# Output projections that end tile by tile over three or four slots, with tile 0 turned before tile 1's last slot

## The edit

The last three slots (four at the second junction) are done for tile 0 and then for tile 1. Tile 0's rows are turned before tile 1's last slot, `begin` no longer turns them, and the warm-up products change: those before and after tile 0's turn go, five are left at the second junction, and 17 instead of 6 stand before tile 1's turn at the fifth. VectorE takes the halves of tile 0, then those of tile 1, with a weight split between the halves of tile 1 or ahead of them. ScalarE's squares of the second junction follow that order.

```diff
-        O_FULL = {1: 0, 2: 1, 3: 2, 4: 4, 5: 7}
+        O_FULL = {1: 0, 2: 2, 3: 4, 4: 6, 5: 9}
...
-        BUSY = {2: (8, 4, L_IN[0] + 2), 3: (0, 5, FFN_IN + 2), 4: (0, 12, L_IN[1] + 2), 5: (0, 12, None)}
+        EV_TAIL, OD_TAIL, FFN_TAIL = 3, 4, 3
...
+            def out_tail(i, s, order, first, second, ready):
+
+                end = len(order) - 1
+                for t, slots in enumerate((first, second)):
+                    for n in slots:
+                        pe.wait_ge(lo_done, s + n + 1)
+                        if t == 1 and n == end:
+                            for b in range(2):
+                                turn_rows_of(i, 0, b)
+                        mm = out_mm(s, order, n, t, ready(n) if t == 0 else None)
                         if t == 1:
                             mm.then_inc(used, 1)
-                        elif each or n > n0:
+                        elif n == ends(order, order[n][1]):
                             mm.then_inc(o_full, 1)
...
             def begin(i, first, second=None):
 
                 every, low, high = range(KD), range(4), range(4, KD)
-                early, late, s = BUSY.get(i, (0, 0, None))
-                if early:
-                    keep_busy_before(early, s)
-                for b in range(2):
-                    turn_rows_of(i, 0, b)
-                if late and s is not None:
-                    keep_busy_before(late, s)
-                elif late:
-                    keep_busy(late, 2, G_ALL)
                 if second:
                     first(0, every)
+                    if i == 2:
+                        keep_busy_before(5, L_IN[0] + 2)
                     second(0, low)
                     turn_rows_of(i, 1, 0)
                     second(0, high)
                     turn_rows_of(i, 1, 1)
                 else:
                     first(0, every)
-                    keep_busy(6, 2, G_ALL)
+                    keep_busy(17, 2, G_ALL)
                     for b in range(2):
                         turn_rows_of(i, 1, b)
                 first(1, every)
...
-            out_pair(OD_OUT, OUT_ODD, False)
+            pe.wait_ge(r_lo, 8)
+            tail = range(8 - OD_TAIL, 8)
+            out_tail(2, OD_OUT, OUT_ODD, tail, tail, lambda n: None)
...
-                tiles = [(t, n) for t in range(NT) for n in range(2)]
-                for c in range(FT // 2 - 2):
...
-                for t, n in tiles:
-                    for c in (FT // 2 - 2, FT // 2 - 1):
-                        mm = down(c, t, n)
-                        if (t, n) == tiles[-1]:
-                            mm.then_inc(used, 1)
-                    if (t, n) != tiles[-1]:
-                        mm.then_inc(o_full, 1)
+                for n in range(2):
+                    for c in tail:
+                        pe.wait_ge(lo_done, s0 + FT + c + 1)
+                        mm = down(c, 0, n)
+                    mm.then_inc(o_full, 1)
+                for n in range(2):
+                    mm = down(tail[0], 1, n)
+                mm.then_inc(used, 1)
+                for c in tail[1:]:
+                    mm = down(c, 1, 0)
+                mm.then_inc(o_full, 1)
+                for b in range(2):
+                    turn_rows_of(4, 0, b)
+                for c in tail[1:]:
+                    down(c, 1, 1).then_inc(used, 1)
...
-                out_pair(L_WO[l], OUT_L, True, (s_lo, 2 * l + 1))
+                out_tail(3 + 2 * l, L_WO[l], OUT_L, (2, 3), (1, 2, 3), lambda n: (s_lo, 2 * l + 1) if n == 2 else None)
...
-            for t, b in ((0, 0), (1, 0), (0, 1)):
-                squares_of(t, b)
+            for b in range(2):
+                squares_of(0, b)
+            for n in (4, 5):
+                ahead(OD_OUT + n)
+            squares_of(1, 0)
             hi_x(2, 0)
+            ahead(OD_OUT + 6)
             squares_of(1, 1)
-            ahead(OD_OUT + 6)
             hi_x(2, 1)
...
                 ahead(EV_OUT + 4)
                 dve.wait_ge(odd_gain_in, 16)
-                dve.wait_ge(used, EV_OUT + 6)
-                for t in range(NT):
-                    joined(1, t, 0, 1.0)
-                ahead(EV_OUT + 5)
-                dve.wait_ge(o_full, O_FULL[1] + 1)
-                joined(1, 0, 1, 1.0)
+                for b in range(2):
+                    dve.wait_ge(o_full, O_FULL[1] + b + 1)
+                    joined(1, 0, b, 1.0)
                 ready(1, 0)
                 finish(1, 0)
+                dve.wait_ge(used, EV_OUT + 6)
+                joined(1, 1, 0, 1.0)
+                low_part(1, 0)
+                ahead(EV_OUT + 5)
                 dve.wait_ge(used, EV_OUT + 8)
-                own(plus(1, 1))
-                low_half(1, 0, 0)
-                own.sync()
-                summed(1, 1, 1)
+                joined(1, 1, 1, 1.0)
                 ready(1, 1)
-                low_half(1, 0, 1)
                 finish(1, 1)
                 low_part(1, 1)
...
                 ready(2, 0)
                 centre(2, 0)
+                finish(2, 0)
+                dve.wait_ge(used, OD_OUT + 6)
+                plus(1, 0).then_inc(added, 1)
+                ahead(OD_OUT + 4)
+                low_half(2, 0, 0)
+                times_gain(1, 0)
                 summed(2, 1, 0)
-                finish(2, 0)
+                low_half(2, 0, 1)
                 dve.wait_ge(used, OD_OUT + 8)
                 plus(1, 1).then_inc(added, 1)
-                low_part(2, 0)
+                ahead(OD_OUT + 5)
                 times_gain(1, 1)
                 summed(2, 1, 1)
...
                 half(1, 0)
-                if i == 3:
-                    low_half(i, 0, 0)
+                if i != 5:
+                    low_part(i, 0)
+                ahead(mid)
                 half(1, 1)
-                if i == 3:
-                    low_half(i, 0, 1)
                 ready(i, 1)
-                if i == 4:
-                    low_part(i, 0)
```

More of the change, by code:

```diff
@@ L663, in out_slot @@
                 mm.then_inc(used, 1)
-            def out_pair(s, order, each, rows_ready=None):
-                n0 = len(order) - 2
-                pe.wait_ge(lo_done, s + len(order))
-                for t in range(NT):
-                    for n in (n0, n0 + 1):
-                        mm = out_mm(s, order, n, t, rows_ready if t == 0 and n == n0 else None)
+            def out_tail(i, s, order, first, second, ready):
[7 more added lines that the diff above has]
+                        mm = out_mm(s, order, n, t, ready(n) if t == 0 else None)
                         if t == 1:
                             mm.then_inc(used, 1)
-                        elif each or n > n0:
+                        elif n == ends(order, order[n][1]):
                             mm.then_inc(o_full, 1)
@@ L954, in _ @@
             gates_and_out(11)
[L955 to L958, removed]
+            pe.wait_ge(y_split, 2 * OUT_EVEN[4][0] + 2)
+            out_slot(EV_OUT, OUT_EVEN, 4)
+            pe.wait_ge(y_split, 8)
+            tail = range(8 - EV_TAIL, 8)
+            out_tail(1, EV_OUT, OUT_EVEN, tail, tail, lambda n: None)
             begin(1, wide_part(1, OD_V, 0), wide_part(1, OD_V, 1))
@@ L1000, in _ @@
             pe.wait_ge(r_norm, RH)
-            for n in range(6):
+            for n in range(8 - OD_TAIL):
                 if n == 3:
@@ L1032, in feed_forward @@
                 tiles = [(t, n) for t in range(NT) for n in range(2)]
-                for c in range(FT // 2 - 2):
+                tail = range(FT // 2 - FFN_TAIL, FT // 2)
+                for c in range(FT // 2 - FFN_TAIL):
                     pe.wait_ge(lo_done, s0 + FT + c + 1)
@@ L1038, in feed_forward @@
                     mm.then_inc(used, 1)
-                pe.wait_ge(lo_done, s0 + FT + FT // 2)
                 pe.wait_ge(y_split, Y_FFN + FT)
-                for t, n in tiles:
-                    for c in (FT // 2 - 2, FT // 2 - 1):
-                        mm = down(c, t, n)
-                        if (t, n) == tiles[-1]:
-                            mm.then_inc(used, 1)
-                    if (t, n) != tiles[-1]:
-                        mm.then_inc(o_full, 1)
+                for n in range(2):
[13 more added lines that the diff above has]
+                    down(c, 1, 1).then_inc(used, 1)
             for l in range(DEPTH):
@@ L1110, in between @@
                             pe.wait_ge(pt_done[h], A_L[l] + 9)
-                        out_slot(L_WO[l], OUT_L, 1)
+                        pe.wait_ge(lo_done, L_WO[l] + 2)
+                        out_mm(L_WO[l], OUT_L, 1, 0)
                 pe.wait_ge(gates_done, l + 1)
                 attention(pairs_sparse(l), A_L[l], lambda g: (s_out, 4 * l + g + 1), between, l)
-                out_pair(L_WO[l], OUT_L, True, (s_lo, 2 * l + 1))
+                out_tail(3 + 2 * l, L_WO[l], OUT_L, (2, 3), (1, 2, 3), lambda n: (s_lo, 2 * l + 1) if n == 2 else None)
                 if l == 0:
@@ L1483, in squares_of @@
```

(30 more changed lines are left out.)

## The program it belongs to

```python
def second_block(x, ...):
    h = layer_norm(x, ln_in_g, ln_in_b)
    for l in range(DEPTH):
        m = hybrid_mixer(h, w_in[l], ..., w_o[l])        # ends with [attention, conv] @ w_o
        h = layer_norm(ALPHA * h + m, ln1_g[l], ln1_b[l])
        if l % 2 == 0:
            f = swiglu(h, ffn_wg[l // 2], ffn_wu[l // 2], ffn_wd[l // 2])
        else:
            f = moe_swiglu(h, moe_router[l // 2], ...)
        h = layer_norm(ALPHA * h + f, ln2_g[l], ln2_b[l])
    return h
```

## Where the time went without the edit

| | before |
|---|---|
| median of 3 runs | 1381.17 us (1379.94 to 1381.62) |
| span of the profiled execution, which is the time it took in the profile | 1380.5 us |
| TensorE matmul busy | 1350.9 us (98%) |
| weight loads of TensorE | 1181.4 us (86%) |
| VectorE busy | 974.7 us (71%) |
| ScalarE busy | 766.5 us (56%) |
| mean granted TensorE clock | 0.995 |

### Its profile

How to read it: one execution, slowest core, us unless ns; L and a number is a source line. 1 busy time by engine, 2 the same in 40 slices (tenths; PEclk the granted TensorE clock), 3 DMA queues, 4 the chain that set the end, 5 groups by cost and what they waited for, 6 DMA issues and landing times.

```text
span 1380.5 us, 21606 instructions
## 1 busy us (share of the span) xinstructions
PE 1350.9 (98%) x8554; PEld 1181.4 (86%) x8554; DVE 974.7 (71%) x1359; ACT 766.5 (56%) x932; POOL 104.7 (8%) x116
## 2 busy tenths in 40 slices
PE   7999999999999999999999999999999999999995
PEld 7998888878977888889999889888888888888884
DVE  6466476564867577766444466868898898898887
ACT  5565488334334338634433327743777677677673
POOL 1000031100002120002322010001000000000000
PEclk9999999999999999999999999999999999999998
DMA  7653443446543635435555545542989989999986
GB/s 282 228 184 123 151 144 134 156 166 226 188 147 145 236 133 202 165 123 182 204 183 180 197 155 192 199 173 100 367 320 348 335 328 348 338 329 357 334 330 244
DMA packets 44422, 306.33 MB, mean 222 GB/s; under 512 B 4960, under 2 KB 5216, under 8 KB 8752
## 3 DMA queue, kind: packets, MB, share of 16 engines
q1 hardware_dynamic: 42048, 296.22, 58.7%
q0 software_dynamic: 2288, 8.91, 1.9%
HBM read 304.07 MB, written 1.05 MB: 221 GB/s over the span
## 4 chain that ended last, share of the span: by engine, by line
PE 83%; DVE 7%; DMA 4%; ACT 3%; issue 2%; POOL 1%; SPq 0%; DVEq 0%; ACTq 0%
PE g_ps L604 18%; PE g_ps L606 18%; PE g_ps L605 17%; PE a_ps L604 6%; PE a_ps L606 6%; PE a_ps L605 6%; PE a_ps L609 5%; DMA raw<-w_dram 4%; PE a_ps L613 3%; PE o_ps L609 3%; DVE w_lo L1684 2%; ACT w_hi L1295 2%; POOL tiny L509 0%; DMA arena<-xT_dram 0%; DVE tiny L1727 0%
## 5 line engine op out<-in xcount | busy, mean ns | idle before, releaser
L1684 DVE TENSOR_TENSOR w_lo<-raw,w_hi 128x2048 fp32r<-128x2048 f32 x238 | 547.5, 2305 | 198.6 <-ACT w_hi L1295 196.3
L1295 ACT ACTIVATE w_hi<-raw 128x2048 fp32r<-128x2048 f32 x238 | 455.6, 1915 | 257.3 <-PE g_ps L606 92.6
L604 PE MATMUL g_ps<-x_hi,w_hi 128*128 128x256 f32 x880 | 252.1, 286 | 0.2 <-DVE w_lo L1684 0.2
L605 PE MATMUL g_ps<-x_lo,w_hi 128*128 128x256 f32 x880 | 249.3, 283 | 0.0
L606 PE MATMUL g_ps<-x_hi,w_lo 128*128 128x256 f32 x880 | 249.2, 283 | 0.0
L604 PE MATMUL g_ps<-w_hi,x_hi 128*128 128x512 f32 (+1 forms) x552 | 208.3, 377 | 3.0 <-DVE x_lo L1776 2.4
L606 PE MATMUL g_ps<-w_hi,x_lo 128*128 128x512 f32 (+1 forms) x552 | 203.5, 369 | 0.0
L605 PE MATMUL g_ps<-w_lo,x_hi 128*128 128x512 f32 (+1 forms) x552 | 203.2, 368 | 0.0
L604 PEld LDWEIGHTS g_ps<-x_hi,w_hi 128*128 128x128 f32 x880 | 169.1, 192 | 4.6 <-issue 4.1
L605 PEld LDWEIGHTS g_ps<-x_lo,w_hi 128*128 128x128 f32 x880 | 169.2, 192 | 0.0
L606 PEld LDWEIGHTS g_ps<-x_hi,w_lo 128*128 128x128 f32 x880 | 169.1, 192 | 0.0
(11 more groups left out here) (335 smaller groups left out, 1975.5 us busy)
## 6 DMA issues: line engine op xcount, KB each, us to landing
raw<-w_dram SPq DMA_DIRECT2D x277, 1024.0 KB, 4.9
arena<-rows_dram POOLq DMA_DIRECT2D x3, 1024.0 KB, 5.3
raw<-w_dram SPq DMA_DIRECT2D x4, 512.0 KB, 7.6
arena<-xT_dram SPq DMA_DIRECT2D x2, 512.0 KB, 5.3
x<-x_dram SPq DMA_DIRECT2D x2, 512.0 KB, 7.5
extra<-extra_dram POOLq DMA_DIRECT2D x1, 1024.0 KB, 5.0
extra<-rows_dram POOLq DMA_DIRECT2D x2, 512.0 KB, 3.9
y_spare<-rows_dram POOLq DMA_DIRECT2D x4, 256.0 KB, 4.3
```

What stands on the lines that cost most here:

```text
L604: pe.matmul(ps, lh, rh, start=start, stop=False, skip_group_check=True)
L605: pe.matmul(ps, lh, rl, start=False, stop=False, skip_group_check=True)
L1295: act.activation(w_hi[w_place(s)][:, :], raw[PLACE[s]][:, :], ACT.Copy).then_inc(hi_done, 1)
L1684: dve.tensor_tensor(w_lo[w_place(s)][:, :], raw[PLACE[s]][:, :], w_hi[w_place(s)][:, :].bitcast(F32), ALU.subtract).then_inc(lo_done, 1)
```

## Measured

The edit hardly moved the run time (+0.32%).

The changed kernel takes 1385.35 us (median of 14 runs, 1382.86 to 1389.22); the kernel before 1380.82 us (14 runs beside them). The ratio is 1.0032 with an interval of 1.0024 to 1.0040: 4.5 us slower.

What follows compares the result with a forecast made beforehand. With TensorE busy 98% of the span, only tile 1's latency at five junctions was taken to count: +1 us at the first, 2 at the second, 0 at the others, 3 in all, giving 1384.0 us (range 1376.5 to 1390.0).

Steps and rivals of the forecast that it cites:

- the junctions are bound by tile 1's latency: At five junctions, tile 1's last slot to its first product; tile 0's products start some 2 us earlier, then wait.
- VectorE's split delays tile 1's last half: A 2.3 us weight split between tile 0's norm and tile 1's last half; third junction: about 1.1 us after the slot.
- the second junction is the worst: Slot 72's split some 13 us later, slot 74 ahead of the last squares: 2 to 4 us more before tile 1's scaling.
- The size, 2 us for this junction: Second junction: 2 us loss taken, from an estimated 2 to 4 us more before tile 1's scaling.
- The first junction, +1 us: First junction, where the split was done earlier before the change: 1 us slower.
- The other three together, 0: Third, fourth and fifth junctions: no net gain or loss together, as tile 1's last half waits for VectorE's split.
- the total of 3 us: Whole kernel: 3 us slower, from +1 us at the first junction, 2 at the second, 0 at the others.

Runs made afterwards that it cites:

- one swap at the second junction: The changed kernel with ScalarE taking tile 1's last squares ahead of the split of slot 74: 1384.20 us, ratio 1.0020 to the kernel before.

## Review

### Why the prediction was right

The main cause of the loss: at the second junction (output projection, norm and the next projections) the four-slot tail frees the weight slots late (blocks of weights that ScalarE and VectorE split into a high and a low part), and the new order puts their splits into tile 1's norm. VectorE's split of weight slot 73 (2.28 us) and ScalarE's split of slot 74 with the load that it waits for (a further wait of 2.18 us on VectorE) stand between tile 1's last sum and VectorE's next step on it, which follows 5.06 us behind the sum instead of 2.36. With only this junction changed the kernel took 1.0036 times the time of the kernel before, and with only this junction put back 0.9995 times.

The prediction was 1384.0 us, slower; the kernel took 1385.35 us, 1.0032 times the 1380.82 us of the kernel before. Point by point:

- *That the junctions are bound by tile 1's latency, so that cut warm-up products and an early start of tile 0 bring little:* right. At the second junction tile 0's products started 3.5 us earlier (some 2 us were forecast; 0.9 of the 3.5 had been gained ahead of the junction), and TensorE waited 6.09 us for tile 1. At the third, five warm-up products (1.41 us) became a wait of 1.70 us.
- *That VectorE's split delays tile 1's last half, at the third junction to about 1.1 us behind its slot:* right. Tile 1's last slot ended at 620.61 us and that half was summed at 621.92, 1.3 us behind.
- *That the second junction is the worst, because slots 72 and 73 are split some 13 us later and ScalarE takes slot 74 ahead of the last squares:* right in kind. The splits came 10.5 and 10.4 us later, and VectorE waited 2.18 us for those squares. Tile 1's scaling, forecast to come 2 to 4 us later, came 1.9 us later, or 2.8 us counted from a junction that was reached 0.9 us earlier. With the squares put first the ratio fell from 1.0032 to 1.0020, a step that the noise does not fully clear; with the split of slot 73 cut to 64 of 2048 columns as well, it fell to 1.0003 (0.9993 to 1.0012), clear of the changed kernel's 1.0024 to 1.0040. This last step is not the split's time alone: it shortened tile 1's chain by 1.3 us, the stretch at half clock behind the wait ended sooner, and the load behind the split could start earlier.
- *The size, 2 us for this junction:* too small. The profiles show 3.1 us at the junction itself, and 3.8 us in the kernel with this junction alone changed; the runs show 5.1 us (0.0037 of 1380.82 us, between the changed kernel and the one with this junction put back). The term left out any cost of TensorE's clock behind the longer wait. With 20 more warm-up products there, and others at the fourth and fifth junctions, the half speed went there, the profile's 3.1 us became 2.3, and the ratio was 1.0023 instead of 1.0032; these two intervals overlap, so that part is not measured sharply. What makes up the difference between 3.1 and 5.1 us stays open; one profiled run for each kernel doesn't settle it.
- *The first junction, +1 us:* wrong in sign. The trace shows -0.6 us. I had counted only VectorE's chain; before the change TensorE had waited 1.07 us for tile 0 there, and the change removed that wait; in its place a wait of 0.54 us for tile 1's norm has come.
- *The other three together, 0:* the runs agree for the total of the four others (ratio 0.9995, 0.9985 to 1.0006, with the second junction put back). The trace's +1.9 us at the fifth came with a stretch at half clock; the same code at that junction ran at full clock in the profile of the kernel that differs by one swap at the second junction, and lost nothing there.

That the total of 3 us came near the 4.5 us measured is partly luck: two misses offset each other, +1 us too much at the first junction and too little at the second.

### What to carry to other kernels

Reordering work so that one tile starts earlier pays only where TensorE does not then wait for the other tile; look first at which wait ends last. When buffers are freed later, the work that refills them moves too: find where in each engine's queue it lands, and keep it out of the latency chain (here two engines put a weight split ahead of a norm's last step). Where TensorE waits for such a chain, taking away warm-up products shortened nothing here: the wait stayed, and at the second junction the clock fell in it.

### What the runs showed of the hardware that I had not expected

The same instructions ran at different clocks in different executions. At the fifth junction, seven warm-up products took 2.89 us in the changed kernel's profile and 1.87 us in the kernel that differs from it only in one swap at the second junction. By windows (from and to in us, length, busy time of TensorE's matmuls, its weight loads, VectorE, ScalarE and GpSimd with the number of instructions in brackets, then granted clock, DMA share, GB/s), the changed kernel and then that one:

```profile
950.00:957.00 7.00, 7.00 (x26) 5.80 (x27) 5.54 (x22) 0.95 (x1) 0.14 (x1) 0.54 0.44 150
```

```profile
951.00:958.00 7.00, 6.68 (x43) 5.33 (x43) 5.89 (x24) 2.48 (x2) 1.67 (x2) 1.00 0.43 152
```

The granted clock is 0.54 in one and 1.00 in the other. A loss of 1 to 2 us that stands in one profile at such a place has to be confirmed by timed runs before it is put down to the code.
